# Attention scores as two 64-row matmuls per step instead of one matmul against zero-padded keys

## The chip, the cores and the metric

One core of one Trainium2 chip runs the whole program. The metric is the device time of one execution in microseconds (us), lower is better. Before the change three timed runs gave 1550.28, 1555.06 and 1556.17 us; their median, 1555.06 us, is what the prediction is measured against.

## The reference, cut to what matters

Four transformer layers run over 256 tokens of width 1024. The mixers are attention layers with 64-wide heads; every score matrix is a product of 64-element queries and keys:

```
scale = HEAD_DIM ** -0.5                                     # HEAD_DIM = 64
s = jnp.einsum('bqgrd,bkgd->bgrqk', qb, kwb) * scale          # sel, win and sink attention, MoBA alike
s = s + rel_tab[rel_bucket(dist)].transpose(2, 3, 0, 1)
p = masked_softmax(s, valid)
o = jnp.einsum('bgrqk,bkgd->bqgrd', p.astype(dt), vwb)
...
z = jnp.einsum('bqhd,bkhd->bhqk', qb, k).astype(jnp.float32) * scale   # stick-breaking attention
```

The first layer has compressed, selected, windowed and sink attention, the second MoBA and stick-breaking attention, the third and fourth ("hybrid") a gated linear attention beside a softmax attention with rotary keys. After each mixer comes a feed-forward layer. The output is the 256 x 1024 activation.

## The kernel before, in words

Everything lies transposed: feature on the partitions, token on the columns. The weights come as 222 tiles of up to 1 MB through a ring of four raw buffers, filled by SyncE's queue (line 2044; the modulation weights come through GpSimd's, line 2027). ScalarE copies each tile to a rounded high part (line 990, `split_high`), VectorE subtracts it to get the low part (line 1403, called from `split_low`, line 1416), and TensorE multiplies with three matmuls per block (lines 545 to 547). The high and low parts are made two tiles ahead.

A 128-partition chunk of queries or keys holds two heads, one on partitions 0 to 63, the other on 64 to 127. The keys are stored twice, each time with the other head's half zeroed (`KZ`, `KCZ`, `KD`). ScalarE makes the two copies with `apart` (line 1001), scaling by a column that is 1 on one half and 0 on the other. In the hybrid layers the keys are first rotated by VectorE (`roped`, line 1534), and ScalarE's `later` (line 1260) waits for that before it makes the two copies.

`attend` is written on three engines and walks over steps; a step is two heads of one block of 128 queries (qt 0: 128 keys, qt 1: 256 keys, in turns). There are 24 + 8 + 8 + 8 = 48 steps in the four mixers. In iteration i

- TensorE (line 696) computes the scores of step i, transposes the probabilities of step i-2 (line 721) into bank 6, and multiplies step i-3's transposed probabilities with the values (line 734, recorded at helper line 550);
- VectorE (line 1597) adds the bias, takes the row maximum and writes the scores to SBUF (line 1614, once per head), and copies the transposed probabilities of odd steps out of bank 6 (line 1628);
- ScalarE (line 1097) takes the exponential of each head (line 1109) and copies the transposed probabilities of even steps (line 999, called at line 1117).

The score matmul of a step (line 713) contracts all 128 partitions: stationary are the 128 queries of both heads, moving are the two zero-padded key copies side by side, 2 x 128 or 2 x 256 columns. Both heads' scores land in one bank, 4 or 5 by turns, so the scores of step i wait until VectorE has read both heads of step i-2. A float32 matmul is issued as two weight loads and two matmuls (two passes).

Between two iterations each engine takes a piece of "fill" work (`weave`, `weave_before`): a piece of the next projection on TensorE, the next weight split and modulation sums (line 1433) on VectorE, splits and evictions on ScalarE. All queues are in order, so the order of the pieces is the order of the work.

Stick-breaking attention (`stick`, line 858) computes each head's scores with two float32 matmuls (`first`, lines 825 to 831) against the zero-padded `KD`; one iteration later `second` (line 834) uses VectorE's result. In the hybrid layers `fill2` (line 938) transposes four output chunks through banks 1, 2 and 3; `weights` (line 894) is the one place of the kernel with matmuls of 64 contracted partitions.

Of the kernel before, what the change touches and what calls it, by code (L numbers as in the profile page):

```python
# [7 lines left out]
F = mybir.dt.float32  # L8
# [6 lines left out]
S = 256  # L15
# [202 lines left out]
def build(nc, wall, xin, vecs, consts, onehot, sinks, table, gup, crow, out, scratch):  # L218
# [3 lines left out]
    with ctx:  # L222
# [72 lines left out]
        s_kz = sem("roped_keys")  # L295
# [105 lines left out]
        with ExitStack() as ph:  # L401
            cd.KCZ = sb([128, 2, S], F, ph)
            cd.QC = sb([128, 4, S], F, ph)
            cd.QD = sb([128, 4, S], F, ph)
            cd.KD = sb([128, 4, 2, S], F, ph)
# [4 lines left out]
        with ExitStack() as ph:  # L410
# [5 lines left out]
            hy.KZ = sb([128, 4, 2, S], F, ph)  # L416
# [23 lines left out]
        def pairs(m, qt, q, kz, v, bias, ob, sums, grouped=True, sink=None):  # L440

            made = []
            for c in range(4):
# [3 lines left out]
                a.q = q[:, c, 128 * qt:128 * qt + 128]  # L447
                a.kz = (kz if grouped else kz[:, c, :, :])[:, :, 0:a.K]
# [10 lines left out]

        def by_turns(a, b):  # L460
            return [x for ab_ in zip(a, b) for x in ab_]

        def ab_steps():
            made = []
            for w in range(2):
                two = []
                for qt in range(2):
                    n = 2 * w + qt
                    two.append(pairs(0, qt, ab.QA, ab.KZ[:, w, :, :], ab.VM[:, :, 128 * w:128 * w + 128],
# [5 lines left out]
            for qt in range(2):  # L475
# [3 lines left out]
                two.append(pairs(0, qt, ab.QB, ab.KZ[:, 2, :, :], ab.VM[:, :, 256:384],  # L479
# [5 lines left out]
        def cd_steps():  # L485
            return by_turns(*(pairs(1, qt, cd.QC, cd.KCZ[:, :, :], cd.VC[:, :, :], lambda h: BIAS[:, h, :], qt,
                                    cd.SM[:, 8 * qt:8 * qt + 8]) for qt in range(2)))

        def hy_steps(m):
            return by_turns(*(pairs(m, qt, hy.Q, hy.KZ, hy.V, lambda h: dil, 7 if qt else 0,  # L490
# [43 lines left out]
        def tensor(e):  # L534
# [161 lines left out]
            def attend(steps, m):  # L696
# [6 lines left out]
                for i in range(n + 3):  # L703
                    if i < n:
                        a = steps[i]
                        b = 4 + i % 2
                        claim(b)
                        if m >= 2:
                            q.wait_ge(s_rope, 8 * (m - 2) + 2 * a.c + 1)
                            q.wait_ge(s_kz, 4 * (m - 2) + a.c + 1)  # L710
                        else:
                            q.wait_ge(s_take, inputs_taken(a)[0])
                        e.matmul(banks[b][:, 0:2 * a.K].rearrange("p (h k) -> p h k", h=2), a.q, a.kz, start=True,  # L713
                                 stop=True, skip_group_check=True).then_inc(s_sc, 1)
                        rel[b] = [(s_sm, 2 * (g0 + i) + 2)]
# [102 lines left out]
            def mixer_cd(s):  # L818
# [61 lines left out]
            def hybrid(s, layer):  # L880
# [93 lines left out]
        def scalar(e):  # L974
# [1230 lines left out]
```

## Time and profile before

| | |
|---|---|
| timed runs, median (lowest to highest) | 1555.06 us (1550.28 to 1556.17) |
| profiled execution, its own time | 1556.54 us |
| its span, first to last instruction | 1554.6 us |
| mean granted TensorE clock, share of full speed | 0.939 |
| PE busy, share of the span | 90% |
| DVE busy, share of the span | 58% |
| ACT busy, share of the span | 43% |

PE is TensorE's matmul stream, PEld its weight loads, which overlap the matmuls; DVE is VectorE, ACT is ScalarE. A matmul's record lasts from its issue until its modelled end, so records of matmuls that follow one another overlap; the time that one really takes is read from the distance of two starts. The profiled execution took 1.48 us longer than the median run.

### The profile page before, as it was taken

The numbers are of one execution on the slowest core, as the hardware profiler recorded it, in microseconds if no ns is written. First come the engines' busy times: TensorE is split into PE (matmuls) and PEld (weight loads), VectorE is DVE, ScalarE is ACT, GpSimd is POOL, SyncE is SP. The second block draws the span as 40 slices with busy tenths as digits, with TensorE's granted clock in tenths as the row PEclk, the third lists the DMA queues.
The fourth block names the chain that finished last, engine by engine and source line by source line (L and its number), as shares of the span: only waits on it lengthen the run. The fifth ranks groups of instructions, "written<-read, shape, count | busy, mean of one in ns | idle before, by whom it ended". The sixth has DMA issues, their size and how long they took to land.

```text
span 1554.6 us, 24457 instructions
## 1 busy us (share of the span) xinstructions
PE 1392.6 (90%) x10452; PEld 1313.8 (85%) x10452; DVE 900.5 (58%) x1445; ACT 664.7 (43%) x1084; POOL 23.1 (1%) x48
## 2 busy tenths in 40 slices
PE   2889789999988789999988978999998987899996
PEld 1777579999877788999978867999997877799996
DVE  5577857775566557554455465555445645655443
ACT  1444344434354435444344453544434444544342
POOL 0000000000000000000000000000000000000000
PEclk9899889999989998999999889999998988999998
DMA  9736427766536343544533222454452322254451
GB/s 385 266 122 258 167 90 270 281 236 221 199 134 248 147 163 136 177 169 150 195 132 129 82 82 109 162 177 154 166 200 109 121 82 82 101 196 174 147 176 48
DMA packets 41191, 258.19 MB, mean 166 GB/s; under 512 B 4587, under 2 KB 6795, under 8 KB 16508
## 3 DMA queue, kind: packets, MB, share of 16 engines
q1 hardware_dynamic: 34320, 211.53, 37.7%
q0 software_dynamic: 5856, 42.21, 7.3%
q10 hardware_dynamic: 908, 2.91, 0.5%
q8 instruction: 82, 1.34, 0.3%
q14 instruction: 25, 0.20, 0.0%
HBM read 255.29 MB, written 1.08 MB: 165 GB/s over the span
## 4 chain that ended last, share of the span: by engine, by line
PE 76%; DVE 11%; ACT 7%; issue 3%; DMA 2%; SPq 0%; DVEq 0%; ACTq 0%
PE bank L545 22%; PE bank L546 22%; PE bank L547 22%; PE bank L550 8%; DVE t L1403 5%; ACT t L990 3%; DVE t L1433 2%; DMA t<-wall 2%; DVE t L1406 2%; ACT t L999 1%; DVE t L1614 1%; PE bank L713 1%; ACT t L1109 1%; PE bank L691 1%; DVE t L1628 1%
## 5 line engine op out<-in xcount | busy, mean ns | idle before, releaser
L545 PE MATMUL bank<-t 128*128 128x256 f32 x3056 | 889.9, 291 | 37.6 <-DVE t L1403 19.6
L546 PE MATMUL bank<-t 128*128 128x256 f32 x3056 | 877.0, 287 | 0.0
L547 PE MATMUL bank<-t 128*128 128x256 f32 x3056 | 876.3, 287 | 0.0
L1403 DVE TENSOR_TENSOR t<-t 128x2048 fp32r<-128x2048 f32 (+8 forms) x505 | 552.0, 1099 | 350.3 <-ACT t L990 335.5
L545 PEld LDWEIGHTS bank<-t 128*128 128x128 f32 x3056 | 598.1, 196 | 46.1 <-issue 32.3
L546 PEld LDWEIGHTS bank<-t 128*128 128x128 f32 x3056 | 597.6, 196 | 1.8 <-issue 0.5
L547 PEld LDWEIGHTS bank<-t 128*128 128x128 f32 x3056 | 596.9, 195 | 0.3
L990 ACT ACTIVATE t<-t 128x2048 fp32r<-128x2048 f32 (+3 forms) x213 | 365.0, 1714 | 62.4 <-PE bank L547 58.1
L550 PE MATMUL bank<-t 128*128 128x64 f32 (+9 forms) x962 | 200.5, 361 | 78.6 <-DMA t<-consts 24.7
L550 PEld LDWEIGHTS bank<-t 128*128 128x128 f32 (+4 forms) x962 | 142.7, 213 | 119.1 <-issue 39.1
L1075 ACT ACTIVATE t<-bank 128x256 f32<-128x256 f32 x88 | 33.8, 384 | 280.4 <-PE bank L547 280.4
L1009 ACT ACTIVATE t<-t 128x256 f32<-128x256 f32 x128 | 52.9, 417 | 217.4 <-DVE t L1582 98.3
L1433 DVE CUSTOM_DVE_ANT_0 t<-t 128x1024 f32<-128x1024 f32 x96 | 116.2, 1218 | 19.7 <-DMA t<-crow 10.0
L1406 DVE SCALAR_TENSOR_TENSOR t<-t 128x256 f32<-128x256 f32 (+3 forms) x188 | 83.3, 471 | 44.8 <-ACT t L1015 39.1
L1403 DVE TENSOR_TENSOR t<-t,bank 128x256 f32<-128x256 f32 (+1 forms) x96 | 41.5, 432 | 95.8 <-ACT t L1075 95.8
L1109 ACT ACTIVATE t<-t 128x128 f32<-128x128 f32 (+1 forms) x96 | 42.9, 448 | 83.2 <-DVE t L1614 80.8
L999 ACT ACTIVATE t<-bank 128x256 f32<-128x256 f32 (+4 forms) x126 | 41.7, 366 | 83.5 <-PE bank L547 54.4
L999 ACT ACTIVATE t<-t 128x256 fp32r<-128x256 f32 (+1 forms) x136 | 56.7, 423 | 21.3 <-DVE t L1403 10.8
L721 PEld LDWEIGHTS bank<-t 128*128 128x128 f32 x144 | 18.5, 150 | 37.1 <-ACT t L999 19.7
L713 PE MATMUL bank<-t 128*128 128x256 f32 (+1 forms) x96 | 44.1, 543 | 2.0 <-ACT t L999 2.0
L1614 DVE CUSTOM_DVE_ANT_0 t<-bank,t 128x128 f32<-128x128 f32 (+1 forms) x96 | 31.3, 363 | 20.2 <-PE bank L713 20.0
L721 PE MATMUL bank<-t 128*128 128x128 f32 x144 | 26.4, 296 | 17.1 <-ACT t L999 9.7
(81 smaller groups left out, 323.7 us busy)
## 6 DMA issues: line engine op xcount, KB each, us to landing
t<-wall SPq DMA_DIRECT2D x150, 1024.0 KB, 4.8
t<-wall SPq DMA_DIRECT2D x64, 704.0 KB, 4.1
t<-wall POOLq DMA_DIRECT2D x40, 1024.0 KB, 6.5
t<-wall SPq DMA_DIRECT2D x6, 512.0 KB, 3.7
t<-scratch SPq DMA_DIRECT2D x1, 2048.0 KB, 9.8
t<-wall SPq DMA_DIRECT2D x2, 576.0 KB, 4.0
t<-xin ACTq DMA_DIRECT2D x1, 1024.0 KB, 9.5
out<-t SPq DMA_DIRECT2D x1, 1024.0 KB, 3.9
```

The lines of the kernel that those rows point to most:

```text
L545: e.matmul(out, lh, rh, start=first, stop=False, skip_group_check=True)
L546: e.matmul(out, lh, rl, start=False, stop=False, skip_group_check=True)
L547: return e.matmul(out, ll, rh, start=False, stop=last, skip_group_check=True)
L550: return e.matmul(out, l, r, start=start, stop=stop, skip_group_check=True)
L713: e.matmul(banks[b][:, 0:2 * a.K].rearrange("p (h k) -> p h k", h=2), a.q, a.kz, start=True, stop=True, skip_group_check=True).then_inc(s_ ...
L990: e.activation(wh[k % SPL][:, 0:n], raw[i % RAW][:, 0:n], ACT.Copy).then_inc(s_hi, 1)
L999: return e.activation(dst, src, ACT.Copy, **how)
L1009: e.activation(SQ[c % 2][:, :], src, ACT.Square).then_inc(s_sq, 1)
L1109: e.activation(P.p[i % 3][:, h * a.K:h * a.K + a.K], P.s[i % 2][:, h * a.K:h * a.K + a.K], ACT.Exp, scale=-1.0, bias=nm, accum_out=a.sum[h ...
L1403: return e.tensor_tensor(out, a, b, op)
L1406: return e.scalar_tensor_tensor(out=out, in0=a, scalar=scalar, in1=b, op0=op0, op1=op1)
L1433: t = e.tensor_tensor_reduce(out=w, in0=w, in1=CB[:, :], scale=1.0, scalar=0.0, op0=ALU.mult, op1=ALU.add, accum_out=MODP[:, 2 * n + c:2 * ...
```

## The change

Keys are kept once, with both heads on their own halves of the partitions, and `apart`, `later` and the semaphore `s_kz` go. VectorE's rotation writes the hybrid keys straight into their place. Each step's scores become two matmuls of 64 contracted partitions, one per head, into two banks out of three that go round (4, 5 and 7; 4, 5 and 1 in the hybrid layers). TensorE claims both banks before it issues the first matmul. The stick-breaking scores use 64 partitions too. The transposes in `fill2` use two banks instead of three, since bank 1 now belongs to the scores.

```diff
-            ab.KZ = sb([128, 3, 2, S], F, ph)
+            ab.K = sb([128, 3, S], F, ph)
...
-                a.q = q[:, c, 128 * qt:128 * qt + 128]
-                a.kz = (kz if grouped else kz[:, c, :, :])[:, :, 0:a.K]
+                a.q = [q[64 * x:64 * x + 64, c, 128 * qt:128 * qt + 128] for x in range(2)]
+                a.k = [(k if grouped else k[:, c, :])[64 * x:64 * x + 64, 0:a.K] for x in range(2)]
...
+        def score_bank(m, i, h):
+            return (4, 5, 1 if m >= 2 else 7)[(2 * i + h) % 3]
...
         # TensorE, attend
-                        b = 4 + i % 2
-                        claim(b)
+                        for h in range(2):
+                            claim(score_bank(m, i, h))
                         if m >= 2:
-                            q.wait_ge(s_rope, 8 * (m - 2) + 2 * a.c + 1)
-                            q.wait_ge(s_kz, 4 * (m - 2) + a.c + 1)
+                            q.wait_ge(s_rope, 8 * (m - 2) + 2 * a.c + 2)
                         else:
                             q.wait_ge(s_take, inputs_taken(a)[0])
-                        e.matmul(banks[b][:, 0:2 * a.K].rearrange("p (h k) -> p h k", h=2), a.q, a.kz, start=True,
-                                 stop=True, skip_group_check=True).then_inc(s_sc, 1)
-                        rel[b] = [(s_sm, 2 * (g0 + i) + 2)]
+                        for h in range(2):
+                            b = score_bank(m, i, h)
+                            mm(banks[b][:, 0:a.K], a.q[h], a.k[h]).then_inc(s_sc, 1)
+                            rel[b] = [(s_sm, 2 * (g0 + i) + h + 1)]
...
         # TensorE, stick-breaking
-                    qq, kk = cd.QD[:, h // 2, :], cd.KD[:, h // 2, h % 2, :]
+                    r = slice(64 * (h % 2), 64 * (h % 2) + 64)
+                    qq, kk = cd.QD[r, h // 2, :], cd.KD[r, h // 2, :]
...
-                    yield from transposed(m, range(4, 8), (1, 2, 3))
+                    yield from transposed(m, range(4, 8), (2, 3))
...
         # ScalarE
-            def apart(dst, src):
-                q.wait_ge(s_con, 16)
-                copy(dst[:, 0, :], src, scale=halves[:, 0:1])
-                return copy(dst[:, 1, :], src, scale=halves[:, 1:2])
...
-                        return apart(ab.KZ[:, n - 2, :, :], o)
+                        return copy(ab.K[:, n - 2, :], o)
...
-                    return apart(cd.KD[:, (n - 5) // 2, :, :], o)
+                    return copy(cd.KD[:, (n - 5) // 2, :], o)
...
-                        if n % 2 == 0:
-                            q.wait_ge(s_kz, 4 * layer + n // 2 - 3)
...
-                def later(n):
-                    if n >= 5 and n % 2 == 0:
-                        q.wait_ge(s_rope, 8 * layer + n - 4)
-                        apart(hy.KZ[:, (n - 5) // 2, :, :], hy.QP[n % 2]).then_inc(s_kz, 1)
...
         # VectorE
-                dst = hy.Q[:, c, :] if n % 2 else qp
+                dst = (hy.Q if n % 2 else hy.K)[:, c, :]
...
-                        q.wait_ge(s_sc, g + 1)
+                        q.wait_ge(s_sc, 2 * g + 2)
...
-                                out=P.s[i % 2][:, hs], in0=banks[4 + i % 2][:, hs], in1=a.bias[h], scale=-1.0,
+                                out=P.s[i % 2][:, hs], in0=banks[score_bank(m, i, h)][:, 0:a.K], in1=a.bias[h],
+                                scale=-1.0,
```

In numbers of instructions: 48 score matmuls become 96 (192 passes instead of 96, each of half the columns); of ScalarE's copies, 16 in the hybrid layers, 3 in the first and 5 in the second mixer go, and 8 waits for rotated keys; VectorE, the DMA queues and their issues keep their instructions.

## Rows read from the trace of the kernel before

**Rows 1.** The page: the chain that ended last, by engine and by line.
```profile
PE 76%; DVE 11%; ACT 7%; issue 3%; DMA 2%; SPq 0%; DVEq 0%; ACTq 0%
PE bank L545 22%; PE bank L546 22%; PE bank L547 22%; PE bank L550 8%; DVE t L1403 5%; ACT t L990 3%; DVE t L1433 2%; DMA t<-wall 2%; DVE t L1406 2%; ACT t L999 1%; DVE t L1614 1%; PE bank L713 1%; ACT t L1109 1%; PE bank L691 1%; DVE t L1628 1%
```

**Rows 2.** Groups of instructions by line and shape, score matmuls: busy, mean ns | idle before.
```profile
L713 PE MATMUL bank<-t 128*128 128x512 f32 x48 | 28.2, 672 | 0.0
...
L713 PE MATMUL bank<-t 128*128 128x256 f32 x48 | 15.9, 413 | 2.0 <-ACT t L999 2.0
```

**Rows 3.** Timeline (start us, duration us), PE and its loads around a qt 1 step.
```profile
80.07 0.28 PE L547 MATMUL bank<-t 128*128 128x256 f32 x1
80.19 0.59 PE L713 MATMUL bank<-t 128*128 128x512 f32 x1
...
80.62 0.19 PEld L545 LDWEIGHTS bank<-t 128*128 128x128 f32 x1 [0.24 <-issue]
```

**Rows 4.** Timeline, PE: from full matmuls to the first with 64 rows.
```profile
863.71 0.28 PE L547 MATMUL bank<-t 128*128 128x256 f32 x1
...
864.03 0.19 PEld L550 LDWEIGHTS bank<-t 64*128 64x128 f32 x1
...
864.13 0.27 PE L550 MATMUL bank<-t 64*128 64x128 f32 x1
```

**Rows 5.** Timeline, PE: two column tiles in `weights`, then full matmuls.
```profile
868.89 0.70 PE L550 MATMUL bank<-t 64*64 64x64 f32 x5
...
868.90 0.69 PE L550 MATMUL bank<-t 64*64 64x128 f32 x5
...
869.99 1.35 PEld L550 LDWEIGHTS bank<-t 128*128 128x128 f32 x6 [0.18 <-issue]
```

**Rows 6.** Timeline, first hybrid layer, iterations 2 and 3 of its `attend`.
```profile
889.43 0.91 ACT L999 ACTIVATE t<-t 128x256 f32<-128x256 f32 x2 [0.78 <-DVE t L1403]
...
890.24 1.90 ACT L990 ACTIVATE t<-t 128x2048 fp32r<-128x2048 f32 x1
...
892.17 2.29 DVE L1403 TENSOR_TENSOR t<-t 128x2048 fp32r<-128x2048 f32 x1 [1.58 <-ACT t L990]
...
894.29 1.02 PE L713 MATMUL bank<-t 128*128 128x512 f32 x2
...
895.58 0.29 DVE L1614 CUSTOM_DVE_ANT_0 t<-bank,t 128x128 f32<-128x128 f32 x1
...
897.11 0.66 PE L721 MATMUL bank<-t 128*128 128x128 f32 x4 [1.80 <-ACT t L999]
```

**Rows 7.** Timeline, the same layer, iterations 4 and 5.
```profile
900.43 0.91 ACT L999 ACTIVATE t<-t 128x256 f32<-128x256 f32 x2 [1.86 <-DVE t L1403]
...
903.18 2.29 DVE L1403 TENSOR_TENSOR t<-t 128x2048 fp32r<-128x2048 f32 x1 [1.59 <-ACT t L990]
...
906.29 0.39 PE L545 MATMUL bank<-t 128*128 128x256 f32 x1 [2.12 <-DVE t L1403]
```

**Rows 8.** Busy by stretch, same layer (PE, PEld, DVE, ACT, POOL, clock, DMA share, GB/s).
```profile
866.60:880.30 13.70, 12.11 (x70) 10.48 (x71) 3.00 (x11) 4.21 (x7) 0.00 (x0) 0.50 0.14 57
...
907.60:911.00 3.40, 3.40 (x17) 3.30 (x16) 1.13 (x1) 2.24 (x3) 0.00 (x0) 0.50 0.57 239
```

**Rows 9.** Timeline: first and last step whose scores precede the mask before.
```profile
94.91 0.65 PE L713 MATMUL bank<-t 128*128 128x256 f32 x2
...
95.95 0.42 DVE L1614 CUSTOM_DVE_ANT_0 t<-bank,t 128x256 f32<-128x256 f32 x1
...
97.38 0.44 PE L721 MATMUL bank<-t 128*128 128x128 f32 x2 [1.82 <-DVE t L1628]
...
1273.11 1.02 PE L713 MATMUL bank<-t 128*128 128x512 f32 x2
...
1274.40 0.29 DVE L1614 CUSTOM_DVE_ANT_0 t<-bank,t 128x128 f32<-128x128 f32 x1
```

**Rows 10.** Timeline, stick-breaking: PE's matmuls of `second` after a wait.
```profile
535.05 2.44 PE L550 MATMUL bank<-t 128*128 128x256 f32 x16 [1.21 <-DVE t L1406]
```

More of the change, by code:

```diff
@@ L294, in build @@
         s_ah = sem("a_high")
-        s_kz = sem("roped_keys")
         s_gt = sem("gate_exp")
@@ L438, in bc, with pairs @@
             return ap.unsqueeze(2).to_broadcast([ap.shape[0], ap.shape[1], n])
-        def pairs(m, qt, q, kz, v, bias, ob, sums, grouped=True, sink=None):
+        def pairs(m, qt, q, k, v, bias, ob, sums, grouped=True, sink=None):
             made = []
@@ L468, in ab_steps @@
                     n = 2 * w + qt
-                    two.append(pairs(0, qt, ab.QA, ab.KZ[:, w, :, :], ab.VM[:, :, 128 * w:128 * w + 128],
+                    two.append(pairs(0, qt, ab.QA, ab.K[:, w, :], ab.VM[:, :, 128 * w:128 * w + 128],
                                      lambda h: BIAS[:, h, :], qt, ab.SM[:, 32 + 8 * n:40 + 8 * n]))
@@ L478, in ab_steps @@
                 sink.es = ab.SM[:, 72 + 16 * qt:80 + 16 * qt]
-                two.append(pairs(0, qt, ab.QB, ab.KZ[:, 2, :, :], ab.VM[:, :, 256:384],
+                two.append(pairs(0, qt, ab.QB, ab.K[:, 2, :], ab.VM[:, :, 256:384],
                                  lambda h: BIAS[:, 8 + h, :], qt, ab.SM[:, 64 + 16 * qt:72 + 16 * qt], sink=sink))
@@ L485, in cd_steps @@
         def cd_steps():
-            return by_turns(*(pairs(1, qt, cd.QC, cd.KCZ[:, :, :], cd.VC[:, :, :], lambda h: BIAS[:, h, :], qt,
+            return by_turns(*(pairs(1, qt, cd.QC, cd.KC[:, :], cd.VC[:, :, :], lambda h: BIAS[:, h, :], qt,
                                     cd.SM[:, 8 * qt:8 * qt + 8]) for qt in range(2)))
         def hy_steps(m):
-            return by_turns(*(pairs(m, qt, hy.Q, hy.KZ, hy.V, lambda h: dil, 7 if qt else 0,
+            return by_turns(*(pairs(m, qt, hy.Q, hy.K, hy.V, lambda h: dil, 7 if qt else 0,
                                     hy.SM[:, 8 * qt:8 * qt + 8], grouped=False) for qt in range(2)))
@@ L1029, in make_h, with proj_T @@
                     t.then_inc(s_hh, 1)
-            def proj_T(cols, n0, take, ring, first=False, later=None):
+            def proj_T(cols, n0, take, ring, first=False):
                 for t in range(0, len(cols), 2):
@@ L1041, in proj_T @@
                     yield
-                    if later is not None:
-                        for j in range(parts):
-                            later(n0 + t + j)
             def proj_M(cols, n0, take, ring):
@@ L1132, in take @@
                     if n == 8:
-                        return apart(ab.KZ[:, 2, :, :], o)
+                        return copy(ab.K[:, 2, :], o)
                     return copy(ab.QB[:, n - 9, :], o, scale=0.125)
@@ L1189, in take @@
                     if n == 0:
-                        return apart(cd.KCZ[:, :, :], o)
+                        return copy(cd.KC[:, :], o)
                     if n < 5:
@@ L1267, in take_m @@
                     return buf[:, qt, 256 * i:256 * i + 256]
-                drain(proj_T(HY_T[:HY_PRE], 0, take, (0, 1, 2, 3), True, later))
+                drain(proj_T(HY_T[:HY_PRE], 0, take, (0, 1, 2, 3), True))
                 def decays():
@@ L1332, in fill1 @@
                     yield from proj_M(HY_M[:2], 0, take_m, (2, 3))
-                    yield from proj_T(HY_T[HY_PRE:HY_PRE + 2], HY_PRE, take, (2, 3), later=later)
+                    yield from proj_T(HY_T[HY_PRE:HY_PRE + 2], HY_PRE, take, (2, 3))
                     yield from proj_M(HY_M[2:5], 2, take_m, (2, 3))
                 def fill2():
-                    yield from proj_T(HY_T[HY_PRE + 2:], HY_PRE + 2, take, (2, 3), later=later)
+                    yield from proj_T(HY_T[HY_PRE + 2:], HY_PRE + 2, take, (2, 3))
                     yield from proj_M(HY_M[5:], 5, take_m, (2, 3))
                     drain(g)
-                    yield from transposed(m, range(4, 8), (1, 2, 3), scale_of=out_norm)
+                    yield from transposed(m, range(4, 8), (2, 3), scale_of=out_norm)
                 def after(a):
@@ L1969, in fill2 @@
                     drain(g)
-                    yield from transposed(m, range(4, 8), (1, 2, 3), scale_of=out_norm)
+                    yield from transposed(m, range(4, 8), (2, 3), scale_of=out_norm)
                 def after(a, g):
```

6 lines of the change are left out of this document (3 added, 3 removed).

## The prediction

> **What bounds the kernel now.** I read first the page's chain of work that ended last, to see which engine's time is the kernel's time: TensorE has 76% of it, and the score matmuls (line 713) only 1% [rows 1]. Then the groups by shape: the scores keep PE busy for 28.2 + 15.9 = 44.1 us, but those records overlap [rows 2]. The timeline has the real price: a pass of 512 columns starts at 80.19, the next instruction's weights go in at 80.62, so a pass takes 0.43 us [rows 3]. A step of 256 keys costs two passes, 0.86 us, a step of 128 keys half of that, 0.43 us; all 48 steps cost 24 x 0.86 + 24 x 0.43 = 31 us. That is what the change works on directly. The rest to see is in the timelines of `attend`: TensorE waits there for a round of VectorE (mask), ScalarE (exponential, copy) and back. In the first hybrid layer it stands still for 1.80 us before the transposes at 897.11 [rows 6] and for 2.12 us before the projection at 906.29 [rows 7]. Both stops lie downstream of a weight split that came late, because ScalarE was making the zero-padded keys first.
>
> **Part 1, two matmuls of 64 rows.** Per head the columns are halved, so if the two heads ran one after the other the passes would take as long as before. Two things are new. First the **switch** from 128 to 64 rows. The kernel has one such place: a full matmul starts at 863.71; a full one behind it would start 0.12 us later (80.07 to 80.19 [rows 3]), at 863.83. The 64-row matmul's second weight load goes in at 864.03 and its second pass starts at 864.13 [rows 4], so a pass of 128 columns takes about 0.11 us, the first one began about 864.03, and the switch cost 0.20 us. The way back is not in the trace at full clock; I take 0.20 us too, between 0 (weights loaded under the last pass) and 0.3 (the first full load after the two tiles stands 0.18 us idle [rows 5], and the load itself is then uncovered).
>
> Second the **overlap** of the two heads, which sit on different halves of the array's rows. Nothing in the trace runs on two row halves; the nearest rows have two column halves. There the kernel issues, at the half clock (0.50 [rows 8]), eight passes of 64 columns and four of 128, and they start 0.01 us apart (868.89 and 868.90) and are over by 869.99 [rows 5]: 1.10 us. One after the other, with 0.11 us per 128 columns at full clock doubled, they would take 8 x 0.11 + 4 x 0.21 = 1.7 us. So the halves run beside each other, and what is over half of 1.7 is the switch. I take full overlap; the bound on the other side is none.
>
> With both, a step of 128 keys takes 0.20 + 0.21 + 0.20 = 0.61 us instead of 0.43 (+0.18), one of 256 keys 0.20 + 0.43 + 0.20 = 0.83 instead of 0.86 (-0.03). Where TensorE stops before the transposes anyway, this costs nothing; in the timeline that is so in 8 steps, 2 short and 6 long, of which the two stops at 97.38 and 897.11 are shown [rows 6, 9]. Left are 22 x 0.18 - 18 x 0.03 = **+3.4 us**.
>
> **Part 2, stick-breaking scores.** Eight heads switch there and back, with nothing to overlap, since both matmuls of a head use the same half. The way in delays VectorE, on which the next stop waits (1.21 us [rows 10]): 8 x 0.20 = **+1.6 us**. The way back hides in that stop; without it, another 1.6.
>
> **Part 3, the ring of three half-steps.** Before, the scores of step i waited for the masks of step i-2. Now, because both banks are claimed before the first matmul, they wait for head 0 of step i-1, and behind that wait stand the transposes, the values and the whole fill on TensorE's queue; VectorE's next mask waits for the scores. I compared each score's start with the end of the mask before it: in 11 of 48 steps the score came first, from 94.91 (mask over at 95.95 + 0.42 = 96.37) to 1273.11 (1274.40 + 0.29 = 1274.69) [rows 9], 12.1 us in all. But in 8 of them TensorE stopped right afterwards for something that itself follows that mask: at 97.38 for VectorE's copy, 1.0 us after the mask [rows 9]; at 897.11 for the copy behind both exponentials, 895.58 + 0.29 = 895.87, 1.2 us after it [rows 6]. A score step of 0.6 to 0.8 us fits between. The other three waits, 0.2 to 0.7 us, stay: **+1.0 us**. Without that cover it is 12.1.
>
> **Part 4, ScalarE's copies and the wait for rotated keys.** In iteration 2 of the hybrid `attend` ScalarE waits 0.78 us for the rotation and copies for 0.91 us, 889.43 to 890.24, and only then splits the next weight tile; VectorE idles 1.58 us for that split, does its 2.29 us, and the mask of step 2 comes at 895.58 [rows 6]. Without `later` the split starts about 1.6 us sooner (ScalarE has nothing else before it), VectorE takes its half right after the rotation, and the stop of 1.80 us nearly closes: 1.6 us. In iteration 4 the same: 1.86 us of waiting and 0.91 of copying [rows 7], a split that VectorE waits 1.59 us for, and the projection at 906.29 that waits 2.12 us for VectorE. With everything 1.6 us sooner and that split some 3 us sooner, the rotation, the split and the mask follow one another without a hole, and again 1.6 us go. After that second stop the clock is at 0.50, the 1.2 GHz level, for 3.4 us with PE busy throughout [rows 8]. If most of the stop goes I expect the clock to stay up, worth at most 3.4 x 0.5 = 1.7 us, taken as 1.4. Per layer 1.6 + 1.6 + 1.4 = 4.6, in two layers **-9.2 us**. What is late next is TensorE itself. The 8 copies spared in the first two mixers are 8 x 0.46 = 3.7 us of ScalarE (0.91 for two); they stand before waits for VectorE or TensorE, so I count nothing.
>
> **Part 5, the rest.** `s_rope` is awaited one rotation further, but the old wait for the copies lay behind that same rotation: nothing. Two banks for the four transposes: each comes back two iterations later, with a step of TensorE's work between; if that cover is gone, one copy and one subtraction, about 0.9 us per layer. DMA queues, SyncE's and GpSimd's, issue what they issued, and no step moves past them.
>
> **Sum.** 3.4 + 1.6 + 1.0 - 9.2 = -3.2 us. The profiled execution took 1556.54 us, 1.48 over the median; the difference is taken off the median, 1555.06: **1552 us**. A measurement of this kernel can tell about 0.5%, 7.8 us, from no change, so this is "no difference that can be seen".
>
> **Rivals.**
>
> *The heads run one after the other.* Then every visible step costs +0.40 us instead: 40 x 0.40 = 16.0 for 3.4, sum +9.4, 1564.5 us. For it: no row shows two row halves at work. Against: two column halves do run together [rows 5]. Chance 0.12.
>
> *Strict order, a partial overlap.* If matmuls start in program order, the second pass of head 0 runs beside the first of head 1, and three passes stand where there were four: +0.29 and +0.19 us per step, 22 x 0.29 + 18 x 0.19 = 9.8, sum +3.2, 1558 us. Against: in `weights` four passes of the first tile stand in the code ahead of the second tile's first, and that one started 0.01 us after the first of all [rows 5]. Chance 0.10. The Trainium skill ("TensorE: Matmul & The Clock Gate", part 3 on packing small matmuls) says that matmuls start and end strictly in program order; by that rule this rival would be the forecast, and the trace does not agree with it.
>
> *The ring of three becomes the wait, slower.* It decides where the score step is longer than the 1.0 to 1.2 us between the mask and the release of the transposes; then VectorE's mask, TensorE's scores and ScalarE's exponential stand in one line and the 11 waits are paid: -3.2 + 11.1 = +7.9, 1563 us. For it: DVE is what TensorE waits for in these stops. Against: the steps fit, if they overlap. Chance 0.08.
>
> *The switch is free, faster.* If 64-row matmuls do not reconfigure the array when the neighbours are full ones (so the change doesn't do what it says on TensorE), 3.4 + 1.6 fall away: -8.2, 1547 us. The same if the earlier splits also spare the clock elsewhere. Against: the 0.20 us [rows 4]. Chance 0.16.
>
> *ScalarE's relief ends at VectorE.* If VectorE's rotations and masks bound the hybrid iterations, half of 9.2 goes: +1.4, 1556.5 us; inside the forecast's own range.
>
> **How the numbers follow.** The forecast has 0.54: 1552 us, its own range from 1546 (way back free, clock gains elsewhere) to 1558 (the relief halved, the way back at 0.3). The range that holds 8 in 10 reaches to the free switch and to the serial heads: 1544 to 1564 us. Faster by over 0.5% (under 1547.3): 0.10 of the free switch and 0.10 of the forecast, 0.20. Slower (over 1562.8): 0.08 of the serial heads, 0.05 of the ring and 0.02 of the rest, 0.15. Between: 0.65.
>
> **What would show it.** Right: the two heads' first passes start within some 0.02 us; a 64-row step takes 0.6 or 0.8 us, the next full load 0.1 us late; ScalarE's 0.91 us pairs are gone and the splits that stood at 890.24 and behind the copies of 900.43 lie 1.6 to 4 us earlier relative to the layer's first score; the stops before 897.11 and 906.29 are under 1 us; few stops before a score matmul cost anything that the transposes behind it did not wait for. Wrong: head 1 starting when head 0 is over; scores waiting for line 1614 by over 1 us with no stop gone behind them; the hybrid stretch from first score to output projection no shorter than before.

## The result and the profile after

The changed kernel takes **1543.88 us** (median of 7 runs, 1536.85 to 1545.64), the kernel before, on the same chip, 1555.2 us: a ratio of **0.9917, interval 0.9894 to 0.9940**. That is faster by over 0.5%, and 8.1 us under the forecast of 1552 us. The profiled execution took 1545.64 us (span 1543.9) against 1556.54 before.

The page of the changed kernel: the busy line, then the chain by engine and by line. Lines have moved: 548 to 550 are the three matmuls of a block, 553 is the helper that now records the scores too, 724 the transposes, 994 the weight split, 1003 the copy, 1392 VectorE's subtraction and rotation, 1603 the mask.

```profile
PE 1398.8 (91%) x10548; PEld 1322.0 (86%) x10548; DVE 900.6 (58%) x1445; ACT 654.3 (42%) x1060; POOL 23.1 (1%) x48
...
PE 78%; DVE 12%; ACT 6%; issue 2%; DMA 2%; DVEq 0%; ACTq 0%
PE bank L548 22%; PE bank L549 22%; PE bank L550 22%; PE bank L553 10%; DVE t L1392 5%; DVE t L1422 2%; DVE t L1395 2%; ACT t L994 2%; DMA t<-wall 1%; PE bank L724 1%; DVE t L1603 1%; ACT t L1003 1%; PE bank L694 1%; DMA t<-crow 1%; ACT t L1105 1%
```

The chain is TensorE's as before [rows 1]. What has changed shows in the stages.

**The two heads run together.** The timeline of TensorE around a step of 256 keys, changed kernel (start, duration):

```profile
78.64 0.28 PE L550 MATMUL bank<-t 128*128 128x256 f32 x1
78.85 0.70 PE L553 MATMUL bank<-t 64*128 64x256 f32 x4
79.48 0.39 PE L548 MATMUL bank<-t 128*128 128x256 f32 x1
```

Four passes lie in one group that lasts 0.70 us. Their single records start at 78.850 (head 0), 78.857 (head 1), 79.170 and 79.177: two by two, 0.007 us apart. Only the last two raise the semaphore that marks a head's scores as done, so they are the second passes, and 78.857 is head 1's first. The step starts 0.21 us behind the last full matmul, where it was 0.12 [rows 3]. From the last full matmul before the scores to the second full instruction behind them a step of 128 keys takes 0.80 us (0.66 before, **+0.14**), one of 256 keys 1.01 (1.09, **-0.08**), where the transposes follow and the clock is at 1.00. Behind 40 of the 48 steps the transposes follow; the first two steps of each mixer have other work behind them, where the step of 128 keys costs up to 0.19 us more and that of 256 keys 0.03 less (1.07 for 1.10 in the example) or the same. Over all steps that is 20 x 0.14 - 20 x 0.08 = 1.2 and some 0.5 for the other eight, **+1.7 us**. The prediction had +0.18 and -0.03 a step.

**The stops close.** The timeline of the first hybrid layer, iterations 2 to 4, which answers to [rows 6, 7]:

```profile
889.28 1.90 ACT L994 ACTIVATE t<-t 128x2048 fp32r<-128x2048 f32 x1
...
891.42 2.28 DVE L1392 TENSOR_TENSOR t<-t 128x2048 fp32r<-128x2048 f32 x1
...
895.44 0.70 PE L553 MATMUL bank<-t 64*128 64x256 f32 x4
...
896.35 0.66 PE L724 MATMUL bank<-t 128*128 128x128 f32 x4 [0.21 <-ACT t L1003]
...
897.71 1.91 ACT L994 ACTIVATE t<-t 128x2048 fp32r<-128x2048 f32 x1
...
902.96 0.28 DVE L1603 CUSTOM_DVE_ANT_0 t<-bank,t 128x128 f32<-128x128 f32 x1
...
903.85 0.39 PE L548 MATMUL bank<-t 128*128 128x256 f32 x1 [0.55 <-DVE t L1392]
```

ScalarE's pair of 0.91 us for the keys is gone. Counted from the layer's first score (882.73 before, 883.56 now) the first split starts 1.8 us earlier (889.28 for 890.24) and the second 4.4 us (897.71 for 901.25). VectorE takes its half at 891.42 without waiting, and the other at 900.75, right behind the rotation. The stop of 1.80 us before the transposes is 0.21, the one of 2.12 before the projection 0.55: together 3.2 us less, as predicted.

**The clock follows.** Stretches behind the second stop and the whole layer, from the statistics of the norm ahead of it to those of the next norm (columns: length; busy and instructions of PE, PEld, DVE, ACT, POOL; granted clock; DMA share; GB/s). First the changed kernel:

```profile
903.85:907.26 3.41, 3.41 (x28) 3.24 (x28) 1.64 (x3) 2.44 (x4) 0.00 (x0) 1.00 0.85 308
907.26:921.96 14.70, 11.63 (x96) 9.97 (x92) 9.95 (x27) 7.65 (x26) 0.00 (x0) 1.00 0.21 73
...
797.43:954.61 157.18, 140.38 (x1028) 130.59 (x1028) 87.57 (x166) 70.54 (x137) 0.00 (x0) 0.89 0.31 109
```

The same layer of the kernel before, and below it its first mixer, which is wanted later:

```profile
797.53:959.07 161.54, 141.61 (x1013) 131.68 (x1012) 87.76 (x166) 74.11 (x145) 0.00 (x0) 0.88 0.29 105
36.70:213.81 177.11, 151.18 (x1000) 129.79 (x1000) 124.90 (x298) 69.78 (x176) 9.19 (x17) 0.89 0.56 201
```

The 3.4 us at 0.50 that came behind the second stop [rows 8] are gone: the clock stays at 1.00, the 2.4 GHz level. The layer is 4.4 us shorter, the second hybrid layer 5.5 us (161.4 to 155.8): 9.9 us of the 10.9 between the two profiled executions. The first mixer is 1.6 us longer, the feed-forward layer behind it 2.3 shorter, the other stages differ by 1.2 us or less.

The two stops lie in the second half of the layer. So it is cut once more, at the first score matmul of its `attend`. Before: ahead of that matmul, from it to the statistics of the next norm, and the same second part of the second hybrid layer.

```profile
797.96:882.73 84.77, 74.92 (x546) 70.56 (x547) 46.07 (x80) 36.63 (x59) 0.00 (x0) 0.86 0.30 106
882.73:959.50 76.77, 66.69 (x468) 61.12 (x466) 41.69 (x86) 37.48 (x87) 0.00 (x0) 0.91 0.29 105
1261.55:1336.85 75.30, 65.23 (x468) 59.60 (x466) 41.69 (x86) 37.49 (x86) 0.00 (x0) 0.93 0.30 107
```

The changed kernel, the same three stretches:

```profile
797.43:883.56 86.13, 76.28 (x546) 71.80 (x546) 45.98 (x80) 35.71 (x57) 0.00 (x0) 0.84 0.30 105
883.56:954.61 71.05, 64.10 (x483) 58.79 (x482) 41.59 (x86) 34.83 (x80) 0.00 (x0) 0.95 0.32 114
1255.69:1326.72 71.03, 64.06 (x483) 58.74 (x482) 41.60 (x86) 34.83 (x81) 0.00 (x0) 0.95 0.33 114
```

From the first score on, the layers take 71.0 us instead of 76.8 and 75.3, **5.0 us less** in the mean. TensorE's idle time there falls by 3.1 us (10.1 to 7.0, length less busy time). The other 1.9 us go with the half clock: the records of the clock have 13.7 and 10.2 us at 0.50 in these stretches before, 6.8 us in each now.

### The profile page after: what moved, and what is told of

Read it like the earlier page. It is cut to its first block, busy times and chain, and to the rows that moved or that the text cites. A ratio compares the mean times of both kernels' runs of the same rounds, so it can differ in the third digit from the quotient of the medians.

```text
span 1543.9 us, 24654 instructions
## 1 busy us (share of the span) xinstructions
PE 1398.8 (91%) x10548; PEld 1322.0 (86%) x10548; DVE 900.6 (58%) x1445; ACT 654.3 (42%) x1060; POOL 23.1 (1%) x48
## 4 chain that ended last, share of the span: by engine, by line
PE 78%; DVE 12%; ACT 6%; issue 2%; DMA 2%; DVEq 0%; ACTq 0%
PE bank L548 22%; PE bank L549 22%; PE bank L550 22%; PE bank L553 10%; DVE t L1392 5%; DVE t L1422 2%; DVE t L1395 2%; ACT t L994 2%; DMA t<-wall 1%; PE bank L724 1%; DVE t L1603 1%; ACT t L1003 1%; PE bank L694 1%; DMA t<-crow 1%; ACT t L1105 1%
## 5 line engine op out<-in xcount | busy, mean ns | idle before, releaser
L553 PE MATMUL bank<-t 128*128 128x64 f32 (+10 forms) x1154 | 241.5, 381 | 79.2 <-DMA t<-consts 24.3
L553 PEld LDWEIGHTS bank<-t 128*128 128x128 f32 (+5 forms) x1154 | 168.1, 222 | 127.1 <-issue 42.3
L1422 DVE CUSTOM_DVE_ANT_0 t<-t 128x1024 f32<-128x1024 f32 x96 | 116.1, 1218 | 16.7 <-DMA t<-crow 9.7
L1003 ACT ACTIVATE t<-t 128x256 fp32r<-128x256 f32 x120 | 49.4, 412 | 10.5 <-DVE t L1395 10.4
L1392 DVE TENSOR_TENSOR t<-bank,t 128x256 fp32r<-128x256 f32 (+5 forms) x58 | 28.3, 500 | 26.2 <-PE bank L553 24.5
L724 PE MATMUL bank<-t 128*128 128x128 f32 x144 | 30.4, 327 | 5.0 <-DVE t L1618 3.7
```

The source lines that it names most:

```text
L553: return e.matmul(out, l, r, start=start, stop=stop, skip_group_check=True)
L724: t = e.transpose(banks[6][:, 128 * k:128 * k + 128], P.p[j % 3][:, 128 * k:128 * k + 128], ident)
L1003: return e.activation(dst, src, ACT.Copy, **how)
L1392: return e.tensor_tensor(out, a, b, op)
L1422: t = e.tensor_tensor_reduce(out=w, in0=w, in1=CB[:, :], scale=1.0, scalar=0.0, op0=ALU.mult, op1=ALU.add, accum_out=MODP[:, 2 * n + c:2 * ...
```

## The experiments

Each ran beside the kernel before, on the same chip. That kernel's median there was 1553.4 to 1554.0 us, and the ratios are to it.

**1. The copies back.** The hybrid layers get back ScalarE's wait and its two copies per key chunk, into a tile that nobody reads.

```diff
+                def later(n):
+                    if n >= 5 and n % 2 == 0:
+                        q.wait_ge(s_rope, 8 * layer + n - 4)
+                        copy(hy.KX[:, 0, :], hy.K[:, (n - 5) // 2, :], scale=halves[:, 0:1])
+                        copy(hy.KX[:, 1, :], hy.K[:, (n - 5) // 2, :], scale=halves[:, 1:2])
```

> The changed kernel with ScalarE's old burden put back in the two hybrid layers: after each rotated key chunk it waits for the rotation and makes two scaled copies, to a tile that nobody reads. Theory R (the gain is ScalarE's relief in the hybrid layers): each hybrid layer, 157.2 and 155.8 us between its two norms in the changed kernel, goes back to about 161 us, and the kernel to about 1553 us, almost all of the gain. Theory T (the gain is the two row halves working side by side): the hybrid layers stay within 1 us and the kernel at 1544 us. Theory C (the gain is the clock in the feed-forward layers, which the change does not touch): 1544 us, feed-forward layers as in the changed kernel.

Measured: 1559.67 us, ratio 1.0052 (1.0034 to 1.0069). Both hybrid layers take 162.4 us (161.5 and 161.4 before). The timeline of its first hybrid layer (line 995 is the split, 1004 the copy, 1402 VectorE's, 1613 the mask, 554 the scores):

```profile
887.74 0.91 ACT L1004 ACTIVATE t<-t 128x256 f32<-128x256 f32 x2 [0.97 <-DVE t L1402]
...
888.55 1.90 ACT L995 ACTIVATE t<-t 128x2048 fp32r<-128x2048 f32 x1
...
890.49 2.29 DVE L1402 TENSOR_TENSOR t<-t 128x2048 fp32r<-128x2048 f32 x1 [1.59 <-ACT t L995]
...
894.33 0.70 PE L554 MATMUL bank<-t 64*128 64x256 f32 x4 [1.43 <-DVE t L1613]
...
895.42 1.09 PE L725 MATMUL bank<-t 128*128 128x128 f32 x4 [0.38 <-ACT t L1004]
...
900.41 0.91 ACT L1004 ACTIVATE t<-t 128x256 f32<-128x256 f32 x2 [3.52 <-DVE t L1402]
...
903.15 2.29 DVE L1402 TENSOR_TENSOR t<-t 128x2048 fp32r<-128x2048 f32 x1 [1.58 <-ACT t L995]
```

And its clock behind the two stops, then the layer from its first score on:

```profile
895.49:898.90 3.41, 3.41 (x13) 3.05 (x14) 1.06 (x5) 1.39 (x6) 0.00 (x0) 0.50 0.44 180
905.73:909.14 3.41, 2.88 (x13) 2.89 (x14) 1.23 (x5) 3.19 (x8) 0.00 (x0) 0.50 0.70 259
...
880.95:958.49 77.54, 67.40 (x483) 61.77 (x482) 41.78 (x86) 37.44 (x87) 0.00 (x0) 0.91 0.30 105
```

The old row of waits is back: rotation, copies, split, VectorE's 1.6 us for each split, a stop of 1.43 + 0.38 = 1.81 us on TensorE (1.80 before), and the half clock, here behind both stops. From the first score on, the layer takes 77.5 us, 6.5 more than in the changed kernel. With the rest of the change in place, the relief is worth more than the whole gain. One thing differs from before: 1.43 us of the stop now stand ahead of the scores, for the mask. The ring of three has moved a wait there; the stop as a whole is no longer than it was.

**2. The wait alone.** As 1, without the two copies.

> The changed kernel with only the wait for the rotation put back on ScalarE, no copies. Before, ScalarE waited 0.8 to 1.9 us and copied for 0.9 us per chunk. Theory R: half of the gain goes, hybrid layers near 159 us, kernel near 1549 us; if the wait alone did the harm, 1552 us, if the copies alone, 1545 us. Theories T and C: 1544 us.

Measured: 1552.21 us, ratio 0.9996 (0.9982 to 1.0010); both hybrid layers take 159.6 us. The first one from its first score on:

```profile
884.89:958.42 73.53, 64.91 (x483) 59.55 (x482) 41.78 (x86) 35.01 (x80) 0.00 (x0) 0.95 0.32 110
```

There the wait alone, with the next split queued behind it, costs 2.5 us a layer against the changed kernel, and the 0.91 us pairs of copies behind the waits another 4.0, with 6.8 us more at half clock. By the ratios of the times it is 12 us for the wait and 9 for the copies. Both count; which of the two counts more is not settled.

**3. The relief alone.** The kernel before; only the hybrid keys are kept once and `later` goes. The score matmul stays one of 128 rows and reads the same key columns twice.

```diff
-                a.kz = (kz if grouped else kz[:, c, :, :])[:, :, 0:a.K]
+                a.kz = kz[:, :, 0:a.K] if grouped else kz[:, c, 0:a.K].unsqueeze(1).to_broadcast([128, 2, a.K])
...
-                def later(n):
-                    if n >= 5 and n % 2 == 0:
-                        q.wait_ge(s_rope, 8 * layer + n - 4)
-                        apart(hy.KZ[:, (n - 5) // 2, :, :], hy.QP[n % 2]).then_inc(s_kz, 1)
```

> The kernel before with one part of the change: in the hybrid layers VectorE writes the rotated keys straight into their place and ScalarE neither waits nor copies; the 128-row score matmul stays as it was, in its form and time, but reads the unpadded chunk twice, so both heads' scores there hold the sum over both heads. Theory R: hybrid layers fall from 161.4 us to 156 or 157 us, the kernel to about 1546 us. Theory T: 1555 us as before. Theory C: 1555 us, or lower with shorter feed-forward layers and unchanged hybrid layers.

Measured: 1544.61 us, ratio 0.9942 (0.9921 to 0.9963), about -9 us. The hybrid layers take 157.1 and 155.8 us, the same as in the changed kernel's first profile. The first one from its first score on:

```profile
882.43:953.49 71.06, 64.13 (x468) 58.76 (x466) 41.60 (x86) 34.87 (x80) 0.00 (x0) 0.95 0.33 114
```

That is the changed kernel's 71.0 us, with the old score matmuls. The gain there needs nothing of the half rows, and the half rows cost nothing there that shows.

**4. Full rows per head.** The changed kernel with each head's score matmul over all 128 partitions, unpadded.

```diff
-                a.q = [q[64 * x:64 * x + 64, c, 128 * qt:128 * qt + 128] for x in range(2)]
-                a.k = [(k if grouped else k[:, c, :])[64 * x:64 * x + 64, 0:a.K] for x in range(2)]
+                a.q = [q[:, c, 128 * qt:128 * qt + 128] for x in range(2)]
+                a.k = [(k if grouped else k[:, c, :])[:, 0:a.K] for x in range(2)]
```

> The changed kernel with each head's score matmul contracting all 128 partitions of the unpadded chunk, so the scores hold the sum over both heads; banks, ring and waits stay. No switch of the array and no overlap: a step costs two times two passes, 0.43 or 0.86 us, with the next full matmul 0.12 us behind. The timeline of the changed kernel gives 0.15 us more for a step of 128 keys and 0.08 less for one of 256 keys with half rows. Theory R: 24 x 0.15 - 24 x 0.08 = 1.7 us at most, so 1542 to 1544 us, no difference that can be told. Theory T: the gain of the change is lost, 1552 us or more.

Measured: 1541.79 us, ratio 0.9936 (0.9913 to 0.9958), not to be told from the changed kernel. By the step prices above, full rows save 1.7 us, which this comparison can't resolve.

**5. Copies back in the first two mixers.** The changed kernel with a second, scaled copy in each of the 8 places where ScalarE was spared one there.

> The changed kernel with ScalarE's second copy of each key chunk put back in the first two mixers alone (3 and 5 copies of 256 columns, about 0.38 us each, to a tile that nobody reads). The relief in the hybrid layers alone measured 9 us, so the other parts of the change, which the prediction put at 6 us of cost, cost about nothing. Theory S (the eight spared copies, counted at nothing, paid for those costs): the kernel gets 3 us or more slower than the changed one, 1547 us. Theory H (TensorE's costs are there but lie in stretches where it is not the bound): 1544 us, first and second mixer within the spread of the same code, 176 to 179 and 149 to 152 us.

Measured: 1540.01 us, ratio 0.9911 (0.9890 to 0.9932). The 3.7 us of ScalarE work cost nothing that shows, as the prediction had counted. The first mixer even took 174.0 us in its profiled execution, less than in any other.

**6. Each bank claimed singly.** The second head's bank is claimed only after the first head's matmul is issued.

```diff
-                        for h in range(2):
-                            claim(score_bank(m, i, h))
...
                             b = score_bank(m, i, h)
+                            claim(b)
```

> The changed kernel with each of the two score banks claimed just before its own matmul instead of both before the first. Head 0's matmul then no longer waits for the step before. Theory H: the ring's waits are followed by waits that end later anyway, so nothing changes: 1544 us. Rival (the ring of three is a real wait): 1 to 3 us faster, 1541 to 1543 us, with less idle time of TensorE in the first mixer than the 12.2 us of the changed kernel.

Measured: 1539.32 us, ratio 0.9911 (0.9888 to 0.9934): no difference that can be told. The view of the changed kernel's waits on TensorE agrees (waited for: us in total, times, longest):

```profile
PE bank L553 <- DVE t L1603: 3.5, 4, 1.4
...
PE bank L724 <- ACT t L1003: 1.3, 4, 0.4
```

Scores wait for a mask four times, not eleven, 3.5 us in all. The first of these waits, in the changed kernel's timeline:

```profile
95.03 0.49 PE L553 MATMUL bank<-t 64*128 64x128 f32 x4 [1.42 <-DVE t L1603]
95.94 0.64 PE L724 MATMUL bank<-t 128*128 128x128 f32 x2 [0.41 <-DVE t L1618]
```

That is 1.42 us ahead of the scores and 0.41 ahead of the transposes, 1.83 together, where the kernel before stood for 1.82 ahead of the transposes [rows 9]: the cover that the prediction had counted on. Over the four steps, the stops ahead of the scores and of the transposes come to 5.0 us, for 5.9 at the same steps before.

**7. The relief by another road.** The kernel before, with its zero-padded keys; VectorE writes the last addition of the rotation as two halves straight into them, and GpSimd writes the zeros once per layer. ScalarE has no key copies and no wait.

```diff
-                tt(dst, dst, r1, ALU.add).then_inc(s_rope, 1)
+                if n % 2:
+                    tt(dst, dst, r1, ALU.add).then_inc(s_rope, 1)
+                else:
+                    tt(hy.KZ[0:64, c, 0, :], dst[0:64, :], r1[0:64, :], ALU.add)
+                    tt(hy.KZ[64:128, c, 1, :], dst[64:128, :], r1[64:128, :], ALU.add).then_inc(s_rope, 1)
```

> The kernel before, with ScalarE relieved in the hybrid layers in another way: VectorE's last addition of the rotation is split into two over 64 partitions each and writes both zero-padded halves, GpSimd writes the zeros once per layer. Score matmuls and banks as before. If ScalarE's relief is the whole gain, this keeps it: 8 more VectorE instructions of about 0.4 us, hybrid layers at most 1 us over the 157.1 and 155.8 us of the run with the relief alone, kernel 1545 to 1548 us. If the gain needs the half-row matmuls, 1552 us or more.

Measured: 1547.56 us, ratio 0.9950 (0.9930 to 0.9969). The hybrid layers take 158.2 and 157.8 us, between before and after; the extra addition, which puts part of the work back on VectorE, may be why.

**8. Stick-breaking scores on full rows.** The changed kernel, with `r = slice(0, 128)` in `first`.

> The changed kernel with the stick-breaking scores contracting all 128 partitions again, of unpadded chunks, so these scores hold the sum over both heads; 8 switches there and back less. The prediction put them at 1.6 us: second mixer about 147.5 us instead of 149.1, kernel 1542 us; if they are hidden behind VectorE, 149 us and 1544 us.

Measured: 1539.44 us, ratio 0.9906 (0.9889 to 0.9923). The second mixer takes 149.6 us, no less than the 149.1 of the changed kernel: the eight switches there show no cost, though 1.6 us is below what the times alone could resolve.

**9. Both heads on the same half.** The changed kernel with both heads' scores on partitions 0 to 63, so that nothing can overlap.

```diff
-                a.q = [q[64 * x:64 * x + 64, c, 128 * qt:128 * qt + 128] for x in range(2)]
-                a.k = [(k if grouped else k[:, c, :])[64 * x:64 * x + 64, 0:a.K] for x in range(2)]
+                a.q = [q[0:64, c, 128 * qt:128 * qt + 128] for x in range(2)]
+                a.k = [(k if grouped else k[:, c, :])[0:64, 0:a.K] for x in range(2)]
```

> The changed kernel, but both heads of a step read their queries and keys from partitions 0 to 63, so that the two score matmuls sit on the same half of the array's rows and must follow one another. This changes the computation: head 1's scores repeat head 0's. Everything else is as in the changed kernel. A step of 128 keys then takes 0.21 us more of TensorE, one of 256 keys 0.43 us more: 24 x 0.21 + 24 x 0.43 = 15.4 us if every step lies on the path. Theory P (the prediction's accounting: what TensorE's steps cost shows in 40 of 48 steps): 22 x 0.21 + 18 x 0.43 = 12.4 us over the changed kernel of the same call, some 1553 to 1556 us if that one takes 1541 to 1544. Theory H (TensorE's costs in attend mostly vanish in waits for VectorE and ScalarE, as those of parts 1 to 3 did): less than half of it, 0 to 6 us, and no layer longer by over 3 us. In the trace the second head's first pass should start one pass behind the first head's second one, 0.2 us or 0.4 us after its own place in the changed kernel, under both theories; if the two heads still start within 0.02 us of one another, the overlap has nothing to do with the row halves.

Measured: 1559.85 us, ratio 1.0033 (1.0017 to 1.0049); the changed kernel measured beside it (experiment 11) had 0.9912, so the overlap is worth 1.2%, 19 us (15 to 23 by the two intervals). Its timeline at the same step:

```profile
79.16 0.28 PE L550 MATMUL bank<-t 128*128 128x256 f32 x1
79.37 1.13 PE L553 MATMUL bank<-t 64*128 64x256 f32 x4
80.43 0.39 PE L548 MATMUL bank<-t 128*128 128x256 f32 x1
```

The four passes now stand one behind the other (79.370, 79.690, 79.906, 80.122), and from the last full matmul before them to the first behind them it is 1.27 us, not 0.84: +0.43. The first hybrid layer from its first score on:

```profile
885.96:959.45 73.49, 67.19 (x483) 61.79 (x482) 41.68 (x86) 35.01 (x80) 0.00 (x0) 0.95 0.31 110
```

That is 2.5 us over the changed kernel's 71.0, where its eight steps were priced at 4 x 0.21 + 4 x 0.43 = 2.6: in the hybrid layers no cover takes any of it. In the profiled executions (this one and that of experiment 11) the first mixer is 5.4 us longer, for 7.7 by price, and the second 3.2, for 2.6; the first mixer's share is blurred by the half clock. The theory that TensorE's costs in `attend` mostly vanish in waits has fallen.

**10. The last value tile through bank 3.** Experiment 6, with the projection after the second stop starting in the other bank.

```diff
-                    yield from proj_M(m, HY_M[5:], 5, (2, 3))
+                    yield from proj_M(m, HY_M[5:], 5, (3, 2))
```

> The changed kernel with each score bank claimed just before its matmul, and the last value tile of the hybrid layers through bank 3 first instead of bank 2, so that the projection after the second stop finds a free bank. It does the same work. If the 0.55 us that is left of that stop is a wait for its bank, the stop goes and the time is 1 us less than with the banks claimed singly alone, 1538 to 1541 us, give or take what the clock does; if it is VectorE's turn that is awaited, nothing changes.

Measured: 1543.77 us, ratio 0.9942 (0.9921 to 0.9964). The rest of the stop, 0.55 us, is gone from its trace, so it was a wait for the bank; but TensorE's idle time in the layer falls only from 16.8 to 16.6 us and the time doesn't fall. No version tried here beats the changed kernel by more than the intervals.

**11. The changed kernel again**, beside 9 and 10.

> The changed kernel itself, once more, beside the others of this call: 1537 to 1546 us as in its earlier runs. Its trace gives a second sample of where the half clock falls: if the shorter hybrid layers come from the stops that closed, these stops are closed here too (0.2 and 0.6 us) and each hybrid layer takes 153 to 158 us again; the first mixer takes 175 to 180 us.

Measured: 1539.46 us, ratio 0.9912 (0.9893 to 0.9931). The same stops of 0.21 and 0.55 us; hybrid layers of 155.8 and 153.4 us, first mixer 178.7 us.

## Why the prediction was wrong, point by point

Sign, mechanism and place were right; the sum was too small, and the time fell 0.12 us below the range. What failed is **the cost side of the sum, "3.4 + 1.6 + 1.0" for parts 1 to 3**: +6.0 us were set against the gain; the step prices in the traces give +1.7, and none of it can be told in the time. The gain of part 4, -9.2, came out at -10.1. A further part of what the changed kernel gains stands in no term of the sum.

**Part 1, two matmuls of 64 rows.** The switch in took some 0.2 us and the overlap was full, as taken. The step prices were slightly high (+0.18 and -0.03 for +0.14 and -0.08 at most steps), and 8 steps were counted as free, mostly long ones, which are those that save: the term is **+1.7 us** for +3.4. Even this is not seen where it can be looked for: from the first score on, the first hybrid layer takes 71.06 us with the old scores (experiment 3) and 71.05 with the new ones, where the prices say some 0.4 more. In the first mixer, the mean of seven profiled executions with the new scores (the changed kernel twice, experiments 1, 2, 6, 8 and 10) is 178.0 us, that of three with the old ones (before, experiments 3 and 7) 176.5; the feed-forward layer behind it gives the same back (197.5 against 199.0, same executions). The feed-forward difference goes with the half clock: that layer takes 196.8 us with none of it, 197.6 or 197.7 with 3.4 us, 199.0 with 6.8.

**Parts 2 and 3, the stick-breaking scores and the ring.** +1.6 and +1.0 were predicted; nothing is seen of either (experiments 8 and 6), within intervals that are wider than these terms. The cover was read rightly for the ring: a wait ahead of the scores takes its time out of the stop behind them (1.83 for 1.82 us in experiment 6's text, 1.81 for 1.80 in experiment 1).

**Part 4, ScalarE's relief.** Right in its mechanism (experiments 1, 2, 3, 7) and in the stops: 1.6 us predicted for each, 1.59 and 1.57 measured. The clock term, "at most 1.7 us, taken as 1.4" per layer, came to 1.9 in the mean of the two layers: 2.6 in the first, which has 6.9 us less at half clock than before, 1.2 in the second, which has 3.4 less. The prediction had looked at one stretch of 3.4 us alone; that its 1.4 lies between the two is partly chance. Together 5.0 us a layer for 4.6. The other executions bear it out: in the ten hybrid layers of this code (the changed kernel twice, experiments 5, 6 and 8) the part from the first score on takes 70.8 to 71.1 us. For the kernel before there is one profiled execution, so two layers.

**What the sum did not have.** The same ten layers take 153.2 to 157.2 us as a whole, 154.6 in the mean, and the spread lies ahead of the first score. Experiment 8's first hybrid layer in its two parts:

```profile
797.84:880.26 82.42, 72.56 (x547) 67.93 (x547) 45.98 (x80) 35.70 (x57) 0.00 (x0) 0.90 0.31 109
880.26:951.27 71.01, 64.05 (x483) 58.73 (x482) 41.59 (x86) 34.83 (x81) 0.00 (x0) 0.95 0.32 114
```

Ahead of the first score TensorE is idle for 9.9 us in the changed kernel and in the one before alike. The length goes with the half clock: 82.4 us with 17.1 us at 0.50, 83.9 with 20.5, 84.8 with 23.9, 86.1 with 27.3. The ten layers have 82.4 to 86.1, 83.6 in the mean; before has 84.8 and 86.1, and experiments 1, 2, 3 and 7 have 84.7 to 86.2. So the changed kernel often spends less of this stretch at half clock, 1.8 us a layer in the mean, -3.6 in two. The closed stops of the same layer can't be the reason, for they come later; experiment 3, with the same relief and the old scores, shows none of it in its two layers. Its cause is open. The execution profiled with the result has none of it either (86.1 and 84.8 us).

**Part 5** and the 8 copies of part 4 counted at nothing: so it is for the copies (experiment 5). TensorE's idle time in a hybrid layer fell by 3.1 us, from 19.9 to 16.8, which is the two stops; no new wait shows at the two banks of the transposes.

With these sizes the sum is 1.7 + 0 + 0 - 10.1 = -8.4 us, and -12.0 with the 3.6 ahead of the scores. The two series of the changed kernel gave 0.83% and 0.88% less, -12.9 and -13.7 us; the interval of the first is -9.3 to -16.5.

**Rivals.** *Heads one after the other* and *strict order* have fallen by the starts 0.007 us apart. By the rule in the Trainium skill ("TensorE: Matmul & The Clock Gate", part 3 on packing small matmuls) the second pass of head 0, which is ahead of head 1's first in the program, would have started first; it started 0.31 us later, at 79.170 against 78.857. The trace does not agree, and the measurement decides: across row halves the order is not strict. The serial rival was also priced too low: 12.5 us over the forecast, where 19 were measured. *The ring becomes the wait* has fallen: at the four steps where scores wait, TensorE stops for no longer than before. *The switch is free, or the splits spare the clock elsewhere* came nearest, and its 1547 us went less far than the time did. Its first half is wrong (a switch costs 0.2 us). Less half clock elsewhere is what the traces have, but not that the earlier splits bring it. *The relief ends at VectorE* has fallen: VectorE takes its halves without a hole.

**What stays open.** By the ratios the relief is worth 9 us on the kernel before (experiment 3) but 21 on the changed one (0.9917 to 1.0052, experiment 1). From the first score on, the two hybrid layers of experiment 3 are 10.0 us shorter than before, which covers the 9; those of experiment 1 are 13.0 longer than the changed kernel's, which is not the 21. They are 0.8 and 2.3 us longer than in the kernel before, with the same idle time of TensorE (10.1 and 10.2 us for 10.1), so the wait ahead of the scores is not the reason. Ahead of the first score they take 84.9 us each, for 83.6 in the mean of the changed kernel: another 2.5. The rest was not traced.

## What to carry to other kernels

Look behind a matrix engine's stops for the queue that was late: here ScalarE, standing at a wait for VectorE and then copying, with the next weight split behind it in its queue, mattered more than what the change did to the score matmuls that it is named after. Two 64-row matmuls on the two row halves of the array cost TensorE about what one padded matmul costs (+0.14 and -0.08 us a step) as long as they overlap; on one half they made the kernel 1.2% slower. And price the clock with the stop: closing stops of 3.1 us in a layer gave another 1.9 us from half clock that went with them. When a stage's time differs between executions, cut it ahead of and behind the place that was changed before crediting the change.

## What the runs showed of the hardware

Matmuls on different row halves of the array overlap although the second pass of head 0 stands between the first passes of the two heads in program order: the two heads' passes start 0.007 us apart in most steps of `attend`, and 0.04 us at most. On the same half, at a clock of 1.00, head 1's first pass starts 0.3 us (128 keys) or 0.5 us (256 keys) behind head 0's (experiment 9).

The first mixer ran longer at half clock with the half-row scores, at nearly the same length. By stretch, the changed kernel and, for comparison, experiment 4, whose scores have full rows:

```profile
36.58:215.33 178.75, 162.07 (x1048) 142.46 (x1048) 125.32 (x298) 68.41 (x172) 9.19 (x17) 0.81 0.55 199
```

```profile
36.61:212.01 175.40, 153.87 (x1048) 139.75 (x1048) 125.02 (x298) 68.21 (x173) 9.16 (x17) 0.87 0.57 203
```

The mean granted clock is 0.81 with half rows, 0.87 with full rows and 0.89 in the kernel before (its row stands above). In the seven executions with half-row scores and the changed kernel's work in this stage (the changed kernel twice, experiments 1, 2, 6, 8 and 10), 56 to 70 us of it are at 0.50; in the four with full rows (before, experiments 3, 4 and 7), 38 to 46. By the rows TensorE's busy time grows by 10.9 us, while its idle time falls from 25.9 to 16.7 us, so that only 1.6 us of it reach the end. The overlap is not the reason: experiment 9, with half rows that follow one another, has 64.8 us at 0.50. Experiment 5, with ScalarE's extra copies there, has 54.7. What brings the clock down, the half rows themselves or the timing that they change, was not settled; in the hybrid layers from the first score on, it is 6.8 us with either kind of scores (experiment 3 and the changed kernel).
